# Two-layer hybrid decoder step on one core: router tiles placed inside the output projection, gate weights loaded apart, prompt heads multiplied in pairs, last combination with five loads

## The diff under test

- **Projection and routing**: `project_tile` takes the half to do. After tiles 0 and 1 the order is: first half of tile i, router of tile i-2, second half of tile i, columns of tile i-1. The rank sums move behind the columns of tile 3.
- **Gate weights**: chunk 13 (gate) leaves the list; its weights have a small buffer of their own in `work`. The query chunks become 13 to 15, and the first of them takes the buffer of chunk 11. ACT rounds it after the 38th eviction (j = 37) ahead of the gate columns.
- **Gate chain**: Exp and Ln stand between the evictions of query chunks (after n = 3 and n = 4), DVE's parts between the splits, the cumulated sums ahead of query n = 8.
- **Prompt heads**: -c is turned once (`turn_c`), and `minus_c` is one matmul. V is the stationary operand and the turned p moves; two heads form one output bank, one in partitions 0 to 63 and one in 64 to 127. DVE copies the bank once for two heads; the row sums are collected, turned, spread by six pairs of matmuls (`row_sums`) after the pages and multiplied in by DVE. ACT's copies of the turned results (L1701) are gone.
- **Last combination**: five buffers, five loads at once; PE adds the two expert rows in PSUM with the identity as stationary operand (four matmuls per tile), DVE adds x from there, ACT forms sum, square sum and deviation, DVE has two passes over the tile left.
- Several semaphores are merged; their order is the same.

```diff
@@ project_and_route
-                for i in range(NT + 1):
-                    if 1 <= i < NT:
-                        project_tile(l, i)
-                    if i == NT - 1:
-                        pe.wait_ge(S("onehot"), 2 * l + 1)
...
-                    if i:
-                        cols_of(2 * l + 1, i - 1)
-                        router_tile(l, i - 1)
+                project_tile(l, 1)
+                cols_of(2 * l + 1, 0)
+                for i in range(2, NT):
+                    project_tile(l, i, (0,))
+                    router_tile(l, i - 2)
+                    project_tile(l, i, (1,))
+                    cols_of(2 * l + 1, i - 1)
+                pe.wait_ge(S("onehot"), 2 * l + 1)
...
+                router_tile(l, NT - 2)
+                cols_of(2 * l + 1, NT - 1)
+                router_tile(l, NT - 1)
@@ chunks, gate weights
-        chunks.append((cols(w_kv_shared, 1536, 1548), ("tm_mm", 41)))
+        gate_w, gate_lo = view(work, 3616, KD, FH), view(work_r, 3616, KD, FH)
+            sp.wait_ge(S("mt_mm"), 8)
+            sp.dma_start(gate_w, cols(w_kv_shared, 1536, 1548)).then_inc(S("gate_w"), 16)
@@ scalar
-                if j in (22, 26, 31, 36):
+                if j == 34:
+                    act.wait_ge(S("gate_w"), 16)
+                    af(gate_r, gate_w, ACT.Copy).then_inc(S("gate_w"), 1)
+                if j in (22, 26, 31, 37):
                     round_chunk(CH_S + 1 + (j - 20) // 5)
...
-            round_chunk(CH_B)
...
+                if n == 3:
+                    act.wait_ge(S("f_step"), 1)
+                    af(fe, fe, ACT.Exp, scale=-1.0).then_inc(S("f_step"), 1)
+                if n == 4:
+                    act.wait_ge(S("f_step"), 3)
+                    af(fe, fe, ACT.Ln).then_inc(S("f_step"), 1)
@@ tensor, queries
             for n in range(2, 10):
+                if n == 8:
+                    gate_sums()
@@ tensor, heads
+            def turn_c():
+                for q in range(ST):
+                    last = tr(bank(7, P * q, P * q + P, rows=(0, FH)), negc[:, q, :], ident)
             def minus_c(h):
-                for q in range(ST):
-                    last = mm(bank(3, P * q, P * q + P), negc[:, q, h:h + 1].broadcast_to([P, P]), ident, ...)
+                mm(bank(3), ident[0:FH, h:h + 1].broadcast_to([FH, P]), negc_cols[0:FH], start=True, stop=True)
-            def fox_values(h):
...
-                        last = mm(bank(7, FD * i, FD * i + FD), fprT[:, h % 2, o:o + P],
-                                  V[:, q, FD * h:FD * h + FD], start=(q == 0), stop=(q == i))
+            def fox_values(p):
+                pe.wait_ge(S("fp_c"), 6 * p + 6)
+                for r in range(2):
+                    mm(bank(7, 0, P, rows=(64 * r, 64 * r + 64)), V[:, 0, ...], fprT[:, r, 2 * P:3 * P], ...)
+                for q in range(ST):
+                    i0 = max(q, 1)
+                    for r in range(2):
...
+                        last = mm(bank(7, P * i0, SEQ, rows=rows), v_q, moving, start=(q == 0), stop=(q == ST - 1))
             for s in range(FH + 2):
                 if s < FH:
                     fox_logits(s)
+                if s % 2 and s >= 3:
+                    fox_values(s // 2 - 1)
                 if 1 <= s <= FH:
                     fox_turn(s - 1)
-                if s >= 2:
-                    fox_values(s - 2)
                 if s + 1 < FH:
                     minus_c(s + 1)
@@ tensor, last combination
+            for i in range(NT):
+                pe.wait_ge(S(f"yl_in{i}"), 16)
+                for half in range(2):
...
+                    for j in range(2):
+                        last = mm(bank(b, rows=(0, n)), ident[0:n, 0:n], yg1[i][0:n, j, 512 * half:...],
+                                  start=(j == 0), stop=(j == 1))
@@ vector, last combination
+                dve.wait_ge(S("ln_in"), 32 * 4)
+                add_rows(0)
+                for i in range(NT):
+                    if i + 1 < NT:
+                        add_rows(i + 1)
+                    norm_rows(i)
```

More of the change, by code:

```diff
@@ L312, in build @@
         yg = [view(work, 0, 2, D), view(big, 0, 2, D)]
+        yg1 = [view(big, 2 * D * i, 2, D) for i in range(NT)]
+        squares = view(work, 0, D)
         RB = 0
@@ L829, in router_tile, with project_tile @@
                 last.then_inc(S("rt_mm"), 1)
-            def project_tile(l, i):
+            def project_tile(l, i, halves=(0, 1)):
                 n = ROWS[i]
                 pe.wait_ge(S("mix_lo"), NT * l + i + 1)
-                for half in range(2):
+                for half in halves:
                     j = 10 * l + 2 * i + half
@@ L1268, in _, with row_sums @@
                     fox_logits(s)
+                if s % 2 and s >= 3:
+                    fox_values(s // 2 - 1)
                 if 1 <= s <= FH:
                     fox_turn(s - 1)
-                if s >= 2:
-                    fox_values(s - 2)
                 if s + 1 < FH:
                     minus_c(s + 1)
-            pe.wait_ge(S("fp_ev"), FH)
+            pe.wait_ge(S("fp_ev"), FH // 2)
+            pe.wait_ge(S("fp_r"), 1)
+            for i in range(ST):
+                last = tr(bank(3, P * i, P * i + P, rows=(0, FH)), esum_f[:, i, :], ident)
+            last.then_inc(S("fp_r"), 1)
+            def row_sums(p):
+                if p >= 4:
+                    pe.wait_ge(S("tk_cp"), 2 * NT + p - 3)
+                for r in range(2):
+                    last = mm(bank(4 + p % 4, rows=(64 * r, 64 * r + 64)),
+                              ident[0:FH, 2 * p + r:2 * p + r + 1].broadcast_to([FH, FD]), rsum_cols[0:FH], start=True,
+                              stop=True)
+                last.then_inc(S("tk_mm"), 1)
             def turn_page(n):
@@ L1673, in _ @@
             act.wait_ge(S("kv_out"), 64)
+            act.wait_ge(S("fnb"), 1)
+            af(negc_cols[0:FH], bank(7, rows=(0, FH)), ACT.Copy).then_inc(S("fnb_cp"), 1)
             keys_sum(0)
@@ L1697, in _ @@
                     .then_inc(S("fk_cp"), 1)
-            for i in range(ST):
-                act.wait_ge(S("tk_mm"), 2 * NT + i + 1)
-                o = 2048 + 1024 * (i % 2)
-                af(MX[:, 0:6, P * i:P * i + P], ps[:, o:o + 6 * P].rearrange("p (h n) -> p h n", h=6), ACT.Copy) \
-                    .then_inc(S("tk_cp"), 1)
             act.wait_ge(S("fs_step"), 1)
@@ L1727, in _ @@
             experts(1)
-            norm_and_columns(3, columns=False)
+            for i in range(NT):
+                sums_and_deviation(i)
         @block.vector
@@ L2232, in _ @@
             v.tensor_scalar(nmx[:, 0:GR], mx[:, 0:GR], -1.0, None, ALU.mult).then_inc(S("fs_step"), 1)
+            for p in range(FH // 2):
+                dve.wait_ge(S("tk_mm"), 2 * NT + p + 1)
+                v.tensor_tensor(MX[:, p, 0:SEQ], o_cols[:, p], bank(4 + p % 4), ALU.mult).then_inc(S("tk_cp"), 1)
             dve.wait_ge(S("fs_step"), 2)
```

289 lines of the change are left out of this document (163 added, 126 removed).

## What the kernel has to compute

```python
# layer 0: retention (6 heads of 128) beside memory attention (4 heads of 64)
h = x @ w_in_a                      # q, k, v, gate, memory query
mixed = concat(tok, mem_out) @ w_o  # "output projection", 1024 x 1024
x = layer_norm(ALPHA * x + mixed)
# routing: top-1 of 4 groups, top-2 of its 8 experts
logits = x @ [w_group, w_route]     # 1024 x 36
x = layer_norm(ALPHA * x + sum_of_two_expert_rows)
# layer 1: forgetting attention over one shared K/V (12 heads of 64)
kvf = x @ w_kv_shared               # k 768, v 768, f_logit 12
logf = log_sigmoid(f_logit + b_forget);  c = cumsum(logf)
fq, mq = split(x @ w_in_b)
logits = fq @ k * scale + c_q - c_k, causal;  p = softmax(logits);  tok = p @ v
# then memory attention, output projection, routing, experts, last layer_norm as above
```

## Baseline

| | |
|---|---|
| runs | 1586.42, 1590.35, 1588.14 us; median 1588.14 |
| profiled execution | 1593.53 us, span 1591.6 us, mean granted clock 0.892 |
| PE busy | 1294.4 us, 81% |
| DVE / ACT / POOL busy | 505.0 us, 32% / 357.4 us, 22% / 101.3 us, 6% |
| DMA | 316.29 MB, mean 199 GB/s |

### Its profile

How to read it: one execution, slowest core, us unless ns; L and a number is a source line. 1 busy time by engine, 2 the same in 40 slices (tenths; PEclk the granted TensorE clock), 3 DMA queues, 4 the chain that set the end, 5 groups by cost and what they waited for, 6 DMA issues and landing times.

```text
span 1591.6 us, 17891 instructions
## 1 busy us (share of the span) xinstructions
PE 1294.4 (81%) x7095; PEld 890.6 (56%) x7095; DVE 505.0 (32%) x1059; ACT 357.4 (22%) x721; POOL 101.3 (6%) x131
## 2 busy tenths in 40 slices
PE   7999987598798777668897899998598799877750
PEld 6999985466543232235796878783466543232220
DVE  3551176533620000008301057314534620000017
ACT  3112232420111111113212236311520111111110
POOL 0000001000011111102000020000000011111100
PEclk9999998797789999988898969798797789999985
DMA  7222117300589999955114140131600589999953
GB/s 284 93 80 80 54 50 237 97 14 27 212 360 420 421 419 420 420 211 203 40 42 164 44 144 1 32 125 46 201 14 27 206 358 420 420 419 420 420 193 111
DMA packets 101991, 316.29 MB, mean 199 GB/s; under 512 B 23058, under 2 KB 55970, under 8 KB 77090
## 3 DMA queue, kind: packets, MB, share of 16 engines
q1 hardware_dynamic: 88978, 284.98, 46.4%
q0 software_dynamic: 12944, 30.36, 5.1%
HBM read 299.61 MB, written 31.42 MB: 208 GB/s over the span
## 4 chain that ended last, share of the span: by engine, by line
PE 58%; DMA 25%; DVE 10%; ACT 4%; issue 1%; SPq 1%; ACTq 0%; POOLq 0%; DVEq 0%
DMA weight_ring<-in_w_up_dram 16%; PE ps L706 9%; PE ps L708 9%; PE ps L707 9%; PE ps L907 6%; DMA mix_cols<-in_w_down_dram 5%; PE ps L924 3%; PE ps L1239 2%; PE ps L1261 2%; PE ps L827 2%; PE ps L1307 2%; DVE small L1842 1%; PE ps L795 1%; DMA work<-stream_rows,ints 1%; PE ps L1000 1%
## 5 line engine op out<-in xcount | busy, mean ns | idle before, releaser
L907 PE MATMUL ps<-expert_weights,work 128*64 128x512 f32 x512 | 128.7, 651 | 39.5 <-DMA expert_weights<-in_w_up_dram 37.0
L2019 DVE TENSOR_TENSOR work<-ps,work 128x256 f32<-128x256 f32 x32 | 13.6, 425 | 439.4 <-ACT work L1494 439.4
L907 PE MATMUL ps<-weight_ring,work 128*64 128x512 f32 x512 | 119.3, 611 | 36.3 <-DMA weight_ring<-in_w_up_dram 36.3
L907 PEld LDWEIGHTS ps<-expert_weights,work 128*64 128x64 f32 x512 | 39.4, 148 | 126.7 <-issue 73.3
L707 PE MATMUL ps<-weight_ring_r,mix_cols_r 128*128 128x384 f32 (+1 forms) x320 | 110.1, 344 | 0.0
L708 PE MATMUL ps<-mix_cols_r,weight_ring_r 128*128 128x272 f32 (+1 forms) x368 | 106.1, 288 | 0.0
L907 PEld LDWEIGHTS ps<-weight_ring,work 128*64 128x64 f32 x512 | 39.7, 139 | 114.9 <-issue 80.5
L1494 ACT ACTIVATE work<-ps 128x256 f32<-128x256 f32 x32 | 12.3, 383 | 277.7 <-PE ps L907 277.7
L924 PE MATMUL ps<-mix_cols,work 128*64 128x512 f32 x256 | 60.2, 611 | 11.5 <-DVE work L2021 6.7
L706 PE MATMUL ps<-expert_weights_r 128*128 128x512 f32 (+1 forms) x160 | 69.1, 432 | 0.0
L708 PEld LDWEIGHTS ps<-mix_cols_r,weight_ring_r 128*128 128x128 f32 (+1 forms) x368 | 67.8, 184 | 0.5
(11 more groups left out here) (403 smaller groups left out, 2373.7 us busy)
## 6 DMA issues: line engine op xcount, KB each, us to landing
expert_weights<-in_w_up_dram SPq DMA_DIRECT2D x64, 1024.0 KB, 19.6
weight_ring<-in_w_up_dram SPq DMA_DIRECT2D x64, 1024.0 KB, 20.1
expert_weights<-in_w_down_dram SPq DMA_DIRECT2D x32, 1024.0 KB, 21.9
mix_cols<-in_w_down_dram SPq DMA_DIRECT2D x32, 1024.0 KB, 23.1
weight_ring<-in_w_in_a_dram SPq DMA_DIRECT2D x8, 1536.0 KB, 6.5
weight_ring<-in_w_o_dram SPq DMA_DIRECT2D x4, 2048.0 KB, 13.3
weight_ring<-in_w_kv_shared_dram SPq DMA_DIRECT2D x4, 1536.0 KB, 8.0
weight_ring<-in_cache_fox_k_dram SPq DMA_DIRECT2D x12, 384.0 KB, 4.4
```

The costliest lines, as they stand in the source:

```text
L907: last = mm(bank(0, rows=(t.start, t.stop)), xgT[:, k, t], WU[2 * q + j][:, k, :], start=(k == 0), stop=(k == KD - 1))
```

## Measured

Faster: a run takes 4.1% less time than it did.

The changed kernel takes 1523.1 us in the median (1510.6 to 1530.3, 4 runs) against 1587.3 for the kernel before (1583.5 to 1590.4). The ratio is 0.9589 with a 95% interval from 0.9522 to 0.9655. A second set of runs gave 0.9570 (0.9528 to 0.9613). The forecast was 1513, with a range from 1500 to 1532.

A forecast was written before the change was run, and what follows sets the result against it. PE led the chain of waits (58% of the span), its waits and half clock paid twice. Terms of 37.0, 10.1, 6.2, 13.7, 3 and 5 sum to 75.0 us off the 1588.1 median: 1513.1, range 1500 to 1532.

The forecast's parts named there:

- Projection: Projection and routing, both layers: router waits covered by half a tile, full clock, 83.7 to 65.2 us a layer; 37.0 saved.
- Rival 1: Projection: the clock falls at each router, so only idle time goes, 16.4 us less gain, 1529.5 us; chance 12%.
- rival 5: Projection: the clock never rises between routers, +34.8 us a layer, total 1620 us, slower than before; chance 2%.
- Start of the queries: Before the first query matmul: first query chunk loaded about 20 us sooner, away from the stores; 10.1 us saved.
- Gate chain: Last query eviction to first -c matmul: 13.5 us becomes 1.8, less 5.5 for sums kept on PE; 6.2 saved.
- Heads: Prompt heads: step from 6.72 to 5.7 us, 12.2, plus 2.5 at the start, less 1 for row sums; 13.7 saved.
- Values of a pair: Prompt heads: values of two heads run as two streams at once, 2.5 us a pair, bounds 2.2 to 4.7.
- rival 2: Prompt heads: the two streams of values do not overlap, 4.7 us a pair instead of 2.5, 1525 us; chance 10%.
- Behind the pages: After the pages: ACT's copies ahead of Exp gone, 2.4 us, PE no longer alternates with them; 3 saved, bounds 0 and 6.
- Last combination: Kernel's last stage: 34.0 us for five tiles becomes 28 to 29, DVE 4.25 a tile; 5 saved, bounds -3 and +7.
- rival 3: Last combination: five loads at once delay the first tile some 6 us, that stage's gain is gone, 1518 us; chance 12%.
- Rival 4: Prompt heads: latency of DVE or ACT instead of PE bounds them, 5 us less gain, 1518 us; chance 6%.

The follow-up runs named there:

- padded version: The changed kernel with the one matmul that spreads -c padded from 12 to 128 rows: 1508.1 us, ratio 0.9481 to the kernel before.
- padded row sums: The changed kernel with both the -c matmul and the six pairs of row-sum matmuls padded to 128 rows: 1503.3 us, ratio 0.9447 to the kernel before.

## Afterwards

### Why the prediction was right, and where it failed

*Projection, 37.0; measured 38.5.* Right in mechanism and size: no idle time ahead of the first three routers, 1.87 us each, clock 1.00, 63.8 us. The old order put alone into the changed kernel takes 19.1 and 19.2 us back. Rival 1, the clock falling at each router, did not happen, and neither did rival 5.

*Start of the queries, 10.1; measured 10.0.* Right in size. That the load came early was 5.7 of it by the run with the late load; the collision with the stores, named in the prediction, is likely the rest.

*Gate chain, 6.2; measured 5.9* by the prediction's own cut, the first matmul that spreads -c (7.9 to `turn_c`, whose price the prediction had in the heads). Right: 1.7 us from the last eviction to that matmul where 1.8 was forecast, and sums of 5.0 where 5.5 was taken. The run with the late chain gives back 7.7.

*Heads, 13.7; measured 3.2.* This step failed, in one sentence of it: "`minus_c` becomes one matmul of 512 columns, 512/1280 x 2.35 = 0.94". The duration was nearly right, 1.05 us from start to start. What a matmul of 12 rows does to the clock around it was not considered; the prediction watched the clock at the routers, and had the start of the heads at full clock. With 128 rows the stage takes 76.7 us, a saving of 20. Up to the logits of the third head it saves 4.0 (16.5 to 12.5), where the forecast had 2.5 less 1 for turning -c; in the nine steps from there 11.1 (60.5 to 49.3), with a step of 5.6 where 5.7 was forecast; behind the last logits 4.9 (19.8 to 14.9). That this end was at half clock before, for 12.7 us, stands in no term. So the forecast of the step was right, and the 12 rows took 17 us of the 20 back. Some 2 of the 17 are not the clock: with the clock at 1.00 in both, a step with 12 rows is 0.19 us longer (turns 1.24 against 1.15, the spreading matmul 1.05 against 0.95).

*Values of a pair.* The 2.5 taken from the expert products is 2.31 at full clock, so rival 2 is out. Its 4.7 was put a little high: the values of two heads took 2 x 2.18 before, and one head after the other would be 4.5 without the overlap where they meet. The rule that was weighed there, of the Trainium skill, "TensorE: Matmul & The Clock Gate", section "Part 3: Packing small matmuls — row/col tiling", that a load overlaps matmuls in flight only in another row group, does not hold for this form. By it the pair would be, by estimate, its streams of some 2.1 us (2560 columns at 0.32 per 384, from start to start) and 20 loads of 0.14 in the padded version's trace, near 4.9; that trace has two of these loads begin at 917.62, together with the two matmuls that start then.

*Behind the pages, 3; measured 2.8.* Right in number by luck. The copies are gone from ACT, as forecast, but the row sums hold PE for 6.3 us in their place, a price that no term had (the prediction counted only DVE's part of it), and that stretch lost 0.8. The saving is the 3.5 of the pages themselves, which were at half clock at their start before and are not now. The padded row sums show that the 12-row matmuls took a further 3.7 us from the first page on; with them the stretch from the row sums to the first sample values is 7.1 us against the 8.2 of before, 1.1 saved.

*Last combination, 5; measured 6.3.* Right; the five loads (rival 3) cost nothing, and DVE's tile is 3.9 us instead of 4.25.

*Range and rivals.* The time lies between the forecast and rival 2's 1525, as if values did not overlap; that rival named the right stage and the wrong cause. Rival 4, heads bound by DVE or ACT, named the stage too, but PE is busy without a gap there up to its last two steps. No case in the prediction had the clock fall in the heads; that the time still lies within the range is owed to the width that rival 1 gave it, and to some 5 us that the other terms brought beyond their forecast.

### What to carry to other kernels

When a wide matmul is replaced by one with fewer contraction rows, ask what it does to the clock of the work around it, not only how long it takes: if the missing rows can be filled with anything finite against zeros in the stationary operand, the product is the same and the instruction no longer. Work that waits for another engine's copy is best put behind half a tile of other dense work (5.6 us here), not directly behind what it copies. A term that comes out at its forecast number is still to be read in the trace: a stage's saving can come from its neighbour's clock. Where executions spread by more than an edit is worth, compare stages of the traces, cut at the same instructions.

### What the hardware showed that was not expected

TensorE's granted clock does not follow from whether PE is busy. With 12-row matmuls of 1.1 us once per step, PE was busy for 10.00 of 10.00 us and its clock was 0.67, or 0.50 for tens of us; with 128 rows, all else the same, it was 1.00 in the middle of the stage. One such matmul per head, about a tenth of the time, cost the kernel before 44 us. The Trainium skill, "TensorE: Matmul & The Clock Gate", section "Part 1: The HAM clock gate (the "warmup" mystery)", says that the gate is set by how busy the PE has been; busy time as the profile counts it is not enough here, the rows in use matter. How the chip weighs them was not measured: only 12 and 128 rows were tried in these places.
